# Seven block products for the second matrix product of the first MLP, row sums for the modulation, and adding transfers for the sums of weight blocks

## What was changed

- The functions of the second MLP (`mlp`, `down_product`, `h_sum` and so on) take a record `b` that holds weights, semaphores and banks, and are called for both MLPs (`M1`, `M2`). In M1 too, chunks 0 to 2 do the second product by seven block products and chunk 3 by 8 plain tiles. M1's totals are kept in `x`; the p7 result is added there to two totals (`merge_step`).
- `w_sum` on VectorE is gone. GpSimd's queue issues transfers with `accum_op=ALU.add` that add a block of the weights in DRAM onto the raw tile in SBUF (four kinds for each of three chunks, two transfers of 512 KB each); signs of hidden sums and totals are altered to suit.
- w_mod comes transposed, as 48 tiles of 128 output features by 1024. A modulation value is a row sum: one `tensor_tensor_reduce` of 128x1024 for each tile against c spread over all partitions, 64 of them (48, and 16 again for the context's shift and scale), in 24 steps over M1's chunks 0 to 2 in place of 128 smaller ones in 46 steps. One transpose and one addition of b_mod make the rows; they are stored and read back in the last chunk.

The diff, cut to its core:

```diff
+MOD_TILES, CTX_TILES = 6 * KT, 2 * KT
+MOD_SUMS = MOD_TILES + CTX_TILES
+MOD_STEPS = 24
+
+
+def mod_sums(t):
+
+    return max(0, min(MOD_SUMS, -(-MOD_SUMS * t // MOD_STEPS)))
+
+
+def mod_tile(e):
+
+    return e // 2 if e < 2 * CTX_TILES else e - CTX_TILES
+
+
+def mod_end(u):
+
+    return 2 * u + 2 if u < CTX_TILES else u + CTX_TILES + 1
+
+
+def mod_slot(u):
+
+    return u % 2 if u < CTX_TILES else (u - CTX_TILES) % 3
+
+
+def mod_before(u):
+
+    return u - 2 if u < CTX_TILES + 3 else u - 3
+
+
+def mod_count(u):
+
+    return sum(mod_slot(v) == mod_slot(u) for v in range(u + 1))
...
-        wm = [at(f"wm{i}", [P, UK, NC], F32, A + 4 * K * i) for i in range(3)]
-        mod_acc = [at(f"mod_acc{i}", [P, NC], F32, A + 12 * K + 2 * K * i) for i in range(2)]
+        wm = [at(f"wm{i}", [P, D], F32, A + 4 * K * i) for i in range(3)]
+        c_wide = [at(f"c_wide{j}", [P, D], F32, A + (12 - 4 * j) * K) for j in range(2)]
...
+            def add_block(b, dst, summed, i, f, d, v):
+                pool.dma_start(dst, down_quarter(b, i, f, d, v), accum_op=ALU.add).then_inc(summed, 16)
+
+            def add_blocks(b):
+                for i in range(FAST):
+                    for v in range(2):
+                        pool.wait_ge(b.y_raw[v], 16 * (2 * i + 1))
+                        add_block(b, raw_y[v][:], b.y_summed[v], i, 1, 1, v)
+                    for v in range(2):
+                        pool.wait_ge(b.down_lo, down_n(i, "p1", v))
+                        add_block(b, raw_x[v][:], b.x_summed[v], i, 0, 1, v)
+                    for v in range(2):
+                        pool.wait_ge(b.down_lo, down_n(i, "p5", v))
+                        add_block(b, raw_x[v][:], b.x_summed[v], i, 1, 1, v)
+                    for v in range(2):
+                        pool.wait_ge(b.down_lo, down_n(i, "p6", v))
+                        add_block(b, raw_x[v][:], b.x_summed[v], i, 1, 0, v)
+
+            add_blocks(M1)
...
+                for u in range(2, MOD_TILES):
+                    if mod_sums(t_ - 2) < mod_end(mod_before(u)) <= mod_sums(t_ - 1):
+                        act.wait_ge(wm_used, mod_end(mod_before(u)))
+                        wm_load(u)
+                if t_ == 8 * FAST + 7:
+                    act.wait_ge(mod_rowed, 1)
+                    load(mods.rearrange("(r c) -> r c", c=P), mod_row[:], rows_stored)
+                if t_ == 8 * FAST + 8:
+                    act.wait_ge(rows_stored, 32)
                     first_loads()
...
+            def down_high(b, i, p):
...
+                    elif p == "p7":
+                        act.wait_ge(b.y_summed[v], 16 * (i + 1))
+                    else:
+                        act.wait_ge(b.x_summed[v], 16 * (3 * i + X_SUMS[p]))
...
+            def mlp(b, nt, turns, turn_k):
+                split_ready(b.slab)
+                early_and_late(nt, lambda j: w_cols(b.slab, P, j * P), [gp[b.banks["up", 0, j, 0]] for j in range(4)],
+                               lambda ap: ap[:, 0:EARLY], lambda ap: ap[:, EARLY:S],
+                               lambda j: bank_of(b, "up", 0, j, 0), turns, turn_k=turn_k, done=b.up_done)
+                for kind, i, c in mlp_steps()[4:]:
+                    if kind == "up":
+                        up_tile(b, i, c)
+                        if b is M1 and (i, c) == (FAST, 4):
+                            mod_rows()
+                    else:
+                        down_product(b, kind, i)
...
+            def mod_rows():
+
+                pe.wait_ge(wm_used, MOD_SUMS)
+                pe.wait_ge(kept_merged, 1)
+                pe.transpose(aux[0][0:MOD_SUMS, 0:P], mod_sum[:], ident[:]).then_inc(mod_turned, 1)
...
+            def modulation(t_):
+
+                for e in range(mod_sums(t_ - 1), mod_sums(t_)):
+                    u, j = mod_tile(e), 1 if e < 2 * CTX_TILES and e % 2 == 0 else 0
+                    r = MOD_TILES + u if j else u
+                    if e == 0:
+                        dve.wait_ge(c_loaded, 32)
+                    if e >= 2 * CTX_TILES or j:
+                        dve.wait_ge(wm_loaded[mod_slot(u)], 16 * mod_count(u))
+                    if e:
+                        dve.wait_ge(wm_used, e)
+                    dve.tensor_tensor_reduce(junk[:], wm[mod_slot(u)][:], c_wide[j][:], 1.0, 0.0, ALU.mult, ALU.add,
+                                             mod_sum[:, r:r + 1]).then_inc(wm_used, 1)
+
+            def add_mod_rows():
+
+                dve.wait_ge(b_loaded, 32)
+                dve.wait_ge(mod_turned, 1)
+                did(dve.tensor_tensor(mod_row[:], aux[0][0:MOD_SUMS, 0:P], mod_row[:], ALU.add), mod_rowed)
...
+            def add_product(b, i, p):
+
+                for m in range(2):
+                    dst, bank = total(b, p, m), gp[b.banks[p, i, 0, m]]
+                    dve.wait_ge(b.down_done, down_n(i, p, m))
+                    if b is M1 and p == "p7":
+                        left = total(b, "p4", m)
+                        if i:
+                            dve.wait_ge(b.added, added_n(i - 1, "p4", m))
+                        did(dve.tensor_tensor(left, left, bank[:], ALU.add), merge_step)
+                        dve.tensor_tensor(dst, dst, bank[:], ALU.subtract).then_inc(b.added, 1)
+                    elif i or (b is M1 and p != "p6"):
+                        if i:
+                            dve.wait_ge(b.added, added_n(i - 1, p, m))
+                        dve.tensor_tensor(dst, dst, bank[:], ALU.add).then_inc(b.added, 1)
+                    else:
+                        dve.tensor_copy(dst, bank[:]).then_inc(b.added, 1)
...
+            def mlp(b):
+                first_rows, last_rows = totals(b)
+                mods = modulation if b is M1 else (lambda t_: None)
+                down_low(b, 0, "p1")
+                for i in range(NCH):
+                    mods(8 * i)
+                    if i:
+                        h_sum(b, i - 1, "s1b")
+                        up_low(b, i, 1, [0])
+                        part_low(b, i - 1, "p5")
+                        up_low(b, i, 1, [1])
+                        h_sum(b, i - 1, "s2")
+                        down_low(b, i - 1, "p6")
+                        part_low(b, i - 1, "p6")
+                        down_low(b, i - 1, "p2")
+                        part_low(b, i - 1, "p2")
+                        mods(8 * i + 1)
+                        add_product(b, i - 1, "p6")
+                        down_low(b, i - 1, "p4")
+                        part_low(b, i - 1, "p4")
+                    else:
+                        mods(1)
+                    up_low(b, i, 2)
+                    if i:
+                        h_sum(b, i - 1, "s4")
+                        mods(8 * i + 2)
+                        add_product(b, i - 1, "p2")
+                        down_low(b, i - 1, "p3")
+                        part_low(b, i - 1, "p3")
+                    else:
+                        mods(2)
+                    mods(8 * i + 3)
+                    if i == FAST:
+                        dve.wait_ge(b.added, added_n(FAST - 1, "p2"))
+                        add_kept(first_rows[0], 0)
+                        for m in range(2):
+                            ins = dve.tensor_tensor(sum6[:, m, :], sum6[:, m, :], aux[m][:], ALU.add)
+                            did(ins, kept_merged if m else merge_step)
+                    if i:
+                        add_product(b, i - 1, "p4")
+                    if i < FAST:
+                        if i:
+                            down_low(b, i, "p1")
+                            add_product(b, i - 1, "p3")
+                        down_low(b, i, "p7")
+                        part_low(b, i, "p1")
+                        mods(8 * i + 4)
+                        h_sum(b, i, "s3")
+                        part_low(b, i, "p7")
+                        up_low(b, i, 3)
+                        mods(8 * i + 5)
+                        up_low(b, i + 1, 0)
+                        add_product(b, i, "p7")
+                        down_low(b, i, "p5")
+                        mods(8 * i + 6)
+                        h_sum(b, i, "s1a")
+                        mods(8 * i + 7)
+                        continue
...
-            def modulate(e):
-
-                u, row = e // 2, e % 2
-                k, kt = u // UQ, (u % UQ) * UK + row
-                acc = mod_acc[k % 2][:]
-                w = wm[u % 3][:, row, :]
-                c = csil[:, MOD_BLOCKS[k][0], kt:kt + 1]
-                if row == 0:
-                    dve.wait_ge(wm_loaded[u % 3], 16 * (u // 3 + 1))
-                if e:
-                    dve.wait_ge(wm_used, GATE_CREDIT + e)
-                if kt == 0:
-                    ins = dve.tensor_scalar(acc, w, c, None, ALU.mult)
-                else:
-                    ins = dve.scalar_tensor_tensor(acc, w, c, acc, ALU.mult, ALU.add)
-                ins.then_inc(wm_used, 1)
...
-            def w_sum(i, name, vs=range(2)):
-
```

(154 more changed lines are left out.)

958 lines of the change are left out of this document (331 added, 627 removed).

## The program it belongs to

```python
# block 1, last lines: the first MLP (w_up 1024 x 4096, w_down 4096 x 1024)
hn = rmsnorm(x, mlp_norm_g)
hid = jnp.square(jax.nn.relu(jnp.einsum('bsd,df->bsf', hn, w_up)))
x = x + jnp.einsum('bsf,fd->bsd', hid, w_down)

# block 2: modulation vectors from c and c_ctx (w_mod 1024 x 6144)
mod_x = (jax.nn.silu(c) @ w_mod[l] + b_mod[l])[:, None, :]
mod_c = jax.nn.silu(c_ctx) @ w_mod[l] + b_mod[l]
sh1, sc1, gt1, sh2, sc2, gt2 = jnp.split(mod_x, N_MOD, axis=-1)
csh1, csc1, cgt1, csh2, csc2, cgt2 = jnp.split(mod_c, N_MOD, axis=-1)   # only csh1, csc1 are used
h_x = _modulate(x, g_pre_mix[l], sh1, sc1)
h_c = _modulate(ctx, g_pre_mix[l], csh1, csc1)
...
# block 2, the second MLP (same shapes)
y_x = _sq_relu_mlp(_modulate(x, g_pre_mlp[l], sh2, sc2), w_mlp_in[l], w_mlp_out[l])
x = x + gt2 * _rmsnorm(y_x, g_post_mlp[l])
```

## Baseline

| | before |
|---|---|
| measured | 1162.77 us (median of 3) |
| profiled execution: its time, its span | 1162.5 us, 1160.7 us |
| TensorE matmul busy | 1142.1 us (98%), 6050 instructions |
| VectorE busy | 785.5 us (68%), 1150 instructions |
| ScalarE busy | 504.0 us (43%), 873 instructions |
| GpSimd busy | 24.7 us (2%), 23 instructions |
| granted TensorE clock | 0.999 |
| HBM read | 142.46 MB |
| chain that ended last | PE 89%, DVE 6%, ACT 3%, issue 2%, DMA 1% |

### Its profile

How to read it: one execution, slowest core, us unless ns; L and a number is a source line. 1 busy time by engine, 2 the same in 40 slices (tenths; PEclk the granted TensorE clock), 3 DMA queues, 4 the chain that set the end, 5 groups by cost and what they waited for, 6 DMA issues and landing times.

```text
span 1160.7 us, 16203 instructions
## 1 busy us (share of the span) xinstructions
PE 1142.1 (98%) x6050; PEld 929.4 (80%) x6052; DVE 785.5 (68%) x1150; ACT 504.0 (43%) x873; POOL 24.7 (2%) x23
## 2 busy tenths in 40 slices
PE   7999999999999999999999999999999999999997
PEld 6877776698888888888889887678988888888886
DVE  6786667778887786852689234857767657668735
ACT  7755444545234234324541112854545445445431
POOL 0000000000000000000000001600000000000000
PEclk9999999999999999999999999999999999999999
DMA  9412212228767676644325321025143234224302
GB/s 317 135 55 73 73 37 55 74 74 276 246 221 237 217 248 225 220 143 145 127 74 158 108 73 38 25 77 186 53 145 104 78 109 129 90 75 133 119 1 73
DMA packets 84943, 146.42 MB, mean 126 GB/s; under 512 B 7938, under 2 KB 26242, under 8 KB 84866
## 3 DMA queue, kind: packets, MB, share of 16 engines
q1 hardware_dynamic: 61426, 99.12, 26.4%
q10 hardware_dynamic: 23440, 46.28, 12.3%
HBM read 142.46 MB, written 2.13 MB: 125 GB/s over the span
## 4 chain that ended last, share of the span: by engine, by line
PE 89%; DVE 6%; ACT 3%; issue 2%; DMA 1%; ACTq 0%; DVEq 0%
PE gemm L1422 21%; PE gemm L1424 21%; PE gemm L1423 21%; PE gemm L2013 2%; PE gemm L2011 2%; PE gemm L2012 2%; PE aux L1670 2%; PE gemm L1710 1%; PE gemm L1711 1%; PE gemm L1712 1%; PE aux L1463 1%; PE gemm L1620 1%; PE aux L2011 1%; PE aux L2013 1%; PE aux L2012 1%
## 5 line engine op out<-in xcount | busy, mean ns | idle before, releaser
L1422 PE MATMUL gemm<-xt_hi,w_hi 128*128 128x512 f32 (+1 forms) x704 | 254.4, 361 | 0.3 <-DVE xt_lo L2094 0.3
L1424 PE MATMUL gemm<-xt_hi,w_lo 128*128 128x512 f32 (+1 forms) x704 | 253.6, 360 | 0.0
L1423 PE MATMUL gemm<-xt_lo,w_hi 128*128 128x512 f32 (+1 forms) x704 | 253.6, 360 | 0.0
L2104 DVE TENSOR_TENSOR w_lo<-w_raw,w_hi 128x1024 fp32r<-128x1024 f32 (+1 forms) x115 | 135.3, 1204 | 23.4 <-ACT w_hi L1057 17.4
L1422 PEld LDWEIGHTS gemm<-xt_hi,w_hi 128*128 128x128 f32 x704 | 132.7, 188 | 20.7 <-DVE xt_lo L2094 0.5
L1423 PEld LDWEIGHTS gemm<-xt_lo,w_hi 128*128 128x128 f32 x704 | 132.7, 189 | 20.0
L1424 PEld LDWEIGHTS gemm<-xt_hi,w_lo 128*128 128x128 f32 x704 | 132.7, 189 | 19.8
L1057 ACT ACTIVATE w_hi<-w_raw 128x1024 fp32r<-128x1024 f32 x64 | 64.9, 1053 | 108.6 <-DVE mod_acc L2463 63.9
L1422 PE MATMUL gemm<-w_hi,ht_hi 128*128 128x512 f32 x256 | 100.2, 391 | 0.0
L1424 PE MATMUL gemm<-w_hi,ht_lo 128*128 128x512 f32 x256 | 99.7, 389 | 0.0
L1423 PE MATMUL gemm<-w_lo,ht_hi 128*128 128x512 f32 x256 | 99.7, 389 | 0.0
(11 more groups left out here) (317 smaller groups left out, 2069.3 us busy)
## 6 DMA issues: line engine op xcount, KB each, us to landing
wm<-in_w_mod ACTq DMA_DIRECT2D x64, 512.0 KB, 4.7
w_raw<-in_w_up SPq DMA_DIRECT2D x32, 512.0 KB, 4.2
w_raw<-in_w_down SPq DMA_DIRECT2D x32, 512.0 KB, 5.8
w_raw<-in_w_in SPq DMA_DIRECT2D x31, 512.0 KB, 4.8
raw_u<-in_w_mlp_in SPq DMA_DIRECT2D x28, 512.0 KB, 3.9
w_raw<-in_w_out SPq DMA_DIRECT2D x16, 512.0 KB, 4.7
raw_y<-in_w_mlp_out SPq DMA_DIRECT2D x16, 512.0 KB, 4.3
w_raw<-in_w_mlp_out SPq DMA_DIRECT2D x10, 512.0 KB, 4.9
```

The costliest lines, as they stand in the source:

```text
L1422: pe.matmul(bank, lh, rh, start=(k == 0), stop=False)
L1423: pe.matmul(bank, lh, rl, start=False, stop=False)
L1424: mm = pe.matmul(bank, ll, rh, start=False, stop=(k == KT - 1))
L2104: dve.tensor_tensor(w_lo[slot(s)][:, ks, 0:width], raw[q][:, :, 0:width], w_hi[slot(s)][:, ks, 0:width].bitcast(F32), ALU.subtract).then_i ...
```

## A guess before measuring

TensorE was taken to bound both MLPs: 16.2 us for fewer matmuls and perhaps 0.8 us from the modulation's partition sums gave about 1145.8 us; with 2 to 3 us of new waits, 1148.5 us, range 1145 to 1161 us.

## Timing with the edit

The kernel now needs 3.3% more time.

The changed kernel takes 1202.02 us (median of 4 runs, 1197.57 to 1204.85), the one before 1162.85 us in the same comparison; the ratio is 1.0334 (95% interval 1.0302 to 1.0365). The forecast was 1148.5 us. The profiled execution is the fastest of the four (1197.57 us, 4.5 us under their median), with a span of 1195.8 us at a mean granted clock of 0.98.

A forecast was written before the change was run, and what follows sets the result against it.

The forecast's parts named there:

- 72 matmuls fewer at 0.225 us are 16.2 us: First MLP, three chunks: 168 matmuls replace 192 on TensorE, so 72 fewer, worth 16.2 us, all on the chain.
- VectorE's sum, 73 to 75 us of a chunk of 81, fits: First MLP chunk of 360 matmuls: VectorE's work, modulation row sums included, fits tightly, 73 to 75 us of 81.
- 1.284 was put: Modulation in the first MLP: each row sum priced like the 128x1024 operation of 1.284 us, 27 us a chunk.
- the 3.9 us that the prediction took for one go: First MLP, VectorE: steps of two or three row sums, 3.9 us together, stand ahead of splits TensorE needs.
- 2 to 3 us of new waits, with w_mod tiles that take 4.7 us to land: Allowance of 2 to 3 us for waits at chunk borders and around the modulation's late store and reload.
- The forecast of the other side: At 2.2 us a row sum, VectorE needs 95 us per 81 us chunk: about 1188 us; slower by over 0.2%: 0.08.

## Afterwards

### Why the prediction was wrong

**The main cause.** The change is slower because of where and how the modulation waits, not because of the products. A row sum over a turned w_mod needs a whole 512 KB tile. There are three slots for the tiles, two while the first 16 tiles serve two row sums each (the third then holds the spread c_ctx). A step takes 2 to 3 row sums, so a slot comes free, and its next tile is asked for, only about a step ahead of its use. VectorE and ScalarE take their queues in order. VectorE waited 30.5 us for such tiles, ScalarE 37.2 us for the slots (26.2, 7.7 and 3.3 us in three groups), and behind these waits stood the hidden sum and the splits of two of the seven products of a chunk, p1 and p5. TensorE was idle for 38.8 us in four holes, ahead of p1 of chunk 0 and ahead of p5 of each of the chunks 0 to 2. Ahead of p5 the chain of work that ended last goes from a w_mod tile through VectorE's row sums to the hidden sum; ahead of p1 it goes from the row sum through ScalarE's issue of the next load (at 278.20 us) to its high split. The runs put the loss in steps:

| kernel | us | step |
|---|---|---|
| seven products and adding transfers, no w_mod loads, row sums of 32 columns | 1147.9 | |
| and the 64 full row sums at their places, on resident data | 1162.2 | 14.3 |
| and the w_mod loads, for which VectorE does not wait | 1175.6 | 13.4 |
| and VectorE's waits for the tiles (the changed kernel) | 1202.0 | 26.4 |

The third kernel has a wait of ScalarE of its own (25.5 us in all), so the split of the last 39.8 us between its two rows is rough. Their sum is as sure as the time of the changed kernel, whose four runs spread over 7 us.

**"72 matmuls fewer at 0.225 us are 16.2 us": right.** With the modulation all but taken out, the kernel took 1147.9 us against 1162.8 us, and the stage of the first MLP fell from 356.7 to 341.0 us, 15.7 us. In that run the other stages are within 0.2 us of the kernel before.

**"VectorE's sum, 73 to 75 us of a chunk of 81, fits": the term was well priced, and the conclusion was the step that failed.** A row sum measured 1.31 us (1.224 us and 0.082 us to read the accumulator) where 1.284 was put, and a chunk of 360 matmuls held 71.0 us of VectorE's work. But from the sum it was concluded that VectorE keeps up and new waits stay small, and a sum over a chunk does not see the order in it. At a chunk border five to six row sums stand in one go between the two halves of the hidden sum that p5 needs, 7.5 us for six, and not the 3.9 us that the prediction took for one go; five stand ahead of the splits for the first p1. With all data resident the row sums cost 14.3 us. That is the smaller part: with row sums of 32 columns and all loads and waits kept, the kernel was still at 1182.2 us.

**"2 to 3 us of new waits, with w_mod tiles that take 4.7 us to land": the term of the sum that failed, undersized by more than ten times.** The prediction named this wait and gave it no reckoning. Before, 64 tiles went through 46 short steps and three slots, and the loads ran ahead: VectorE waited 1.8 us for them in all. ScalarE stood 63.9 us for slots even then, and TensorE lost nothing by it. After, 48 tiles go through 24 longer steps with no more slots than before. The landing also grew, from 4.7 to 5.6 us in the median and up to 12.4 us. The measured cost in time of loads and waits is 39.8 us, what the kernel regains when it has no w_mod loads and VectorE does not wait for them (1162.2 us).

**The clock was left out.** Behind each of the longer holes TensorE's matmuls start 0.43 us apart in place of 0.23 us, and the granted clock of 400 to 425 us, where TensorE sat idle for 14.3 us, is 0.72. Within it, 422.6 to 425 us, behind the idle stretch, has 0.50, the lower level of 1.2 GHz; 428 to 432 us has 1.00, the 2.4 GHz level. In the changed kernel, ahead of and behind the p5 of chunk 2:

```profile
502.24 8.60 DMA wm<-in_w_mod_turned
510.86 1.23 DVE junk L2341
...
514.85 0.61 DVE part_sum L2398
515.55 1.07 ACT part_hi L1163
516.64 1.24 DVE part_lo L2380
...
518.01 0.77 PE aux L1774
518.78 0.43 PE aux L1775
...
523.47 0.34 PE aux L1774
523.81 0.23 PE aux L1775
```

(The chain that ended last, in order of time: start us, us, what.) The chain goes tile, row sums, hidden sum, high part, low part, p5. The first MLP took 391.0 us against 341.0 us with next to no modulation. 39.5 of the 50 us are more idle time of TensorE, so some 10 us are the lower clock: behind the four holes 41 matmuls start 0.43 us after the one before, 0.2 us too late each, and four 0.56 us after it, which makes 9.5 us. The Trainium skill, "TensorE: Matmul & The Clock Gate" (Wait — 56ns, not 53.3ns?), gives 426.7 ns from start to start at the cold clock for 512 columns, with which the 0.43 us agrees, and 215.7 ns when warm; here the fastest stretch has 0.225 us, and the measurement stands.

**The forecast of the other side (row sums or adding transfers much slower than priced, 1188 us) came within 14 us of the time, by luck and with the wrong mechanism.** The row sum had its price. The adding transfers were free in the second MLP (343.4 against 343.3 us to the end) and, without w_mod beside them, in the first. The 18 of them onto `raw_x` landed in a median 9.7 us beside the w_mod loads and in 7.3 us without; cut to 32 KB each, all 24 let w_mod land in 4.5 us in place of 5.6 us and gave 15.8 us back, so they lengthen the waits but do not make them. The Trainium skill, "DMA: Bandwidth & Descriptors" (Issuing engines are not separate DMA queues), says that transfers issued by different engines run on the same 16 DMA engines and interleave; these times agree, as transfers of GpSimd's queue slowed loads of ScalarE's (5.6 against 4.5 us) and the other way (9.7 against 7.3 us).

**What order alone is worth.** With the row sums of the chunk border and ScalarE's loads for them put behind the splits of p5 and p6, work and transfers unchanged, the kernel took 1184.7 us, 17.4 us less than the changed one. The waits ahead of p5 fell from 29.4 to 4.4 us, and 12.6 us of new ones came up ahead of later products; in the chain of each stands a w_mod tile again, for 6 to 8 us. So placement is a cause, and the one other placement that was tried was not free either. What stays open: how much of the loads' cost is contention and how much the issue from ScalarE's queue, and whether a fourth slot or loads issued a step earlier would do. Neither was tried, nor was the old modulation beside the seven products, which would show whether the gain of 15 us can be had in the complete computation.

### What to carry to other kernels

A sum of an engine's busy time over a stage says whether work fits, not whether it comes in time: for every piece of side work, look at what stands right behind it in the same in-order queue, and add up the longest run of such pieces there. For side work that waits for transfers, compare the tiles that a step uses with the slots: when a step uses nearly as many as there are, a load can be issued only about a step before its use, and much of its landing time can be exposed, on the engine that waits and on the one that issues. Whether more slots would have cured this kernel was not tried. When two changes come together, take the time of one with the other all but removed, as its gain (15 us here) can be real and hidden.

### What was not expected of the hardware

- `tensor_tensor_reduce` of 128x1024 in float32 with a bf16 output shows up as two instructions, 1.224 us and an accumulator read of 0.082 us, and so costs as much as a plain two-input operation of that size (1.22 us) plus the read.
- Adding transfers of 512 KB issued by GpSimd into SBUF differ by kind. The 18 onto `raw_x` in an MLP land in a median 6.5 to 7.3 us without w_mod loads beside them and in up to 9.7 us with them. The 6 onto `raw_y` are slower without w_mod too: 9.0 us in the first MLP (9.5 and 9.2 us in the two kernels without the loads) and 10.2 us in the second, where no w_mod is loaded. The cause is not known. Plain loads of that size mostly take 4 to 6 us. GpSimd spends 1.22 us to issue each (29.38 us for 24).
